# Residual part and experts in one stage by tiles, with most queries between the expert rows

## What was changed

Residual part and experts become one stage. Tile 0's queries are formed row-wise, in 4 blocks of 512 columns: block b gives the scores of section b. Block 0 comes between mix products 1 and 2, block 1 after mix product 3, blocks 2 and 3 between the expert products of sections 0 and 1. The 16 hp of tiles 1 to 3 are formed as columns (384 wide) from pair step 24, halfway through section 1, on. The query weights have a buffer of their own, `m.wq`, and are read twice, 1 MB at a time. VectorE picks section 0 between the residual tiles 1 and 2. TensorE, ScalarE and VectorE have the sections with query work written out instead of looped. The expert sums use 4 PSUM banks instead of 8.

```diff
-QUERY_SLOT = 0
 PAIRS = PEER_HEADS
+ROW_BLOCKS = 4
+QUERY_UNITS = ROW_BLOCKS + HP
...
 def load_query_weights(m, sp, a, layer, pair):
-    sp.dma_start(query_weights(m, pair),
-                 feature_major(a["peer_wq"][layer])[:, :, pair * 2 * P:(pair + 1) * 2 * P]).then_inc(m.query_weights_landed[pair % 2], 16)
+    half = pair % 2
+    sp.dma_start(m.wq[:, :, half * 2 * P:(half + 1) * 2 * P],
...
-def residual(nc, m, a, layer):
-def experts(nc, m, a, layer):
+def residual_and_experts(nc, m, a, layer):
...
-    queries = [(hp, 0, 1) for hp in range(4)] + [(hp, 1, TT) for hp in range(4)] + [(hp, 0, TT) for hp in range(4, HP)]
...
+    done = layer * QUERY_UNITS
+    row_steps = {2: 0, 3: 14}
+    column_steps = 24
+    unrolled = 6
+    def scores_needed(section):
+        return done + (section + 1 if section < ROW_BLOCKS else min(QUERY_UNITS, ROW_BLOCKS + 4 * (section - ROW_BLOCKS + 1)))
...
-        query = sb("query", [P, 2, SEQ])
+        m.wq = sb("wq", [P, KT, HALF])
...
-        ring = [weight_half(1 - QUERY_SLOT, 0), weight_half(1 - QUERY_SLOT, 1), m.mod[:, 0:2 * D], m.mod[:, 2 * D:4 * D],
-                rows_ring[:, 0, :], rows_ring[:, 1, :], weight_half(QUERY_SLOT, 0), weight_half(QUERY_SLOT, 1)]
-        slots_free = 6
+        ring = [m.mod[:, 0:2 * D], rows_ring[:, 1, :], weight_half(1, 0), weight_half(1, 1), weight_half(0, 0), weight_half(0, 1),
+                rows_ring[:, 0, :], m.mod[:, 2 * D:4 * D]]
+        first_of_weights, first_of_norm = 2, 6
...
+            for half in range(2):
+                load_query_weights(m, sp, a, layer, half)
+            sp.dma_start(ln_mix[:, 0, :], a["ln_g"][layer, 0:1, :].to_broadcast([P, D])).then_inc(m.ln_landed, 16)
+            sp.dma_start(ln_mix[:, 1, :], a["ln_b"][layer, 0:1, :].to_broadcast([P, D])).then_inc(m.ln_landed, 16)
             sp.dma_start(keys[:], a["peer_keys_t"][layer].rearrange("h d k -> d h k")).then_inc(m.keys_landed, 16)
...
+            for b in range(1, ROW_BLOCKS):
+                sp.wait_ge(m.query_ready, done + b)
+                for half in range(2):
+                    load_query_weights(m, sp, a, layer, 2 * b + half)
+            for pair in range(PAIRS):
+                sp.wait_ge(m.query_ready, done + ROW_BLOCKS + 2 * max(pair - 1, 0))
                 load_query_weights(m, sp, a, layer, pair)
-            sp.wait_ge(m.query_ready, done + len(queries))
+            sp.wait_ge(m.query_ready, done + QUERY_UNITS)
...
-                if n == slots_free:
-                    pool.wait_ge(m.query_ready, done + len(queries))
+                if n == first_of_weights:
+                    pool.wait_ge(m.mix_out_ready, (layer + 1) * TT)
+                if n == first_of_norm:
+                    pool.wait_ge(m.tile_modulated, (layer + 1) * TT)
...
+        def residual_tile(dve, t):
+            dve.wait_ge(m.mix_out_ready, layer * TT + t + 1)
+            m.vector.link(dve, norm_tile_vector(m, dve, t, m.mod[:, 2 * D:3 * D], ln_mix, scratch_mix,
+                                                (2 * (t % 2), 2 * (t % 2) + 1), moments, stats))
+            m.vector.link(dve, dve.tensor_tensor(m.xm[:, t, :], m.x[:, t, :], m.mod[:, 4 * D:5 * D], ALU.mult))
+            dve.tensor_tensor(m.xm[:, t, :], m.xm[:, t, :], m.mod[:, 3 * D:4 * D], ALU.add).then_inc(m.tile_modulated, 1)
...
+            dve.wait_ge(m.ln_landed, 32 * (2 * layer + 1))
+            if layer == 1:
+                dve.wait_ge(m.mod_row_loaded[1], 16)
             for t in range(TT):
+                if t == 2:
+                    dve.wait_ge(m.key_scores_taken, scores_needed(0))
+                    m.select.begin(sections_before + 1)
+                    for step in range(10):
+                        select_step(dve, 0, step)
+                    select_gates(dve, 0, sections_before + 1)
+                residual_tile(dve, t)
+            def section_pairs(t, section):
+                m.select.begin(sections_before + section + 2)
+                for pair in range(pairs):
+                    dot(dve, t, section, 2 * pair)
+                    dot(dve, t, section, 2 * pair + 1)
+                    select_step(dve, section + 1, pair)
+                    if pair == 12:
+                        select_gates(dve, section + 1, sections_before + section + 2)
+            for t in range(TT):
+                if t < 2:
+                    for q in range(sections):
+                        dve.wait_ge(m.key_scores_taken, scores_needed(t * sections + q + 1))
+                        section_pairs(t, t * sections + q)
...
+            def take_query(hp):
+                act.wait_ge(m.query_ready, done + ROW_BLOCKS + hp + 1)
+                act.copy(query[:, hp % 2, 0:3, :],
+                         m.psum[:, 4 + hp % 2, 0:3 * P].rearrange("p (j k) -> p j k", j=3)).then_inc(m.query_taken, 1)
+            def take_key_scores(hp):
+                act.wait_ge(m.key_scores_ready, done + ROW_BLOCKS + hp + 1)
+                act.copy(by_tile[:, 1:TT, hp // 4, hp % 4, :],
+                         m.psum[:, 6 + hp % 2, 0:3 * P].rearrange("p (t k) -> p t k", k=P)).then_inc(m.key_scores_taken, 1)
+            def query_step(n):
+                for b, begun in row_steps.items():
+                    if n == begun + 9:
+                        take_query_rows(b)
+                    if n == begun + 11:
+                        take_query_turned(b)
+                    if n == begun + 13:
+                        take_row_scores(b)
+                hp, place = divmod(n - column_steps, 4)
+                if 1 <= hp <= HP and place == 1:
+                    take_query(hp - 1)
+                if 1 <= hp <= HP and place == 3:
+                    take_key_scores(hp - 1)
...
+            norm_tile_scalar(m, act, moments)
+            transpose_tile_scalar(m, act, 0, 0, 2)
+            norm_tile_scalar(m, act, moments)
+            take_query_rows(0)
+            take_query_turned(0)
+            take_row_scores(0)
+            exponentials(sections_before + 1)
+            norm_tile_scalar(m, act, moments)
+            transpose_tile_scalar(m, act, 1, 1, 2)
+            norm_tile_scalar(m, act, moments)
+            take_query_rows(1)
+            take_query_turned(1)
+            take_row_scores(1)
+            for t in range(2, TT):
+                transpose_tile_scalar(m, act, t, t, 2)
...
+            def turn_tile(t):
+                pe.wait_ge(m.tile_modulated, layer * TT + t + 1)
+                transpose_tile_tensor(m, pe, m.xm[:, t, :], t, 2)
+            def row_product(b, k):
+                if k == 0:
+                    wait_row_weights(m, pe, layer, b)
+                    if b >= 1:
+                        pe.wait_ge(m.key_scores_taken, done + b)
+                mm = pe.matmul(m.psum[:, 6, :], m.cols[:, k, 0:P], m.wq[:, k, :], start=k == 0, stop=k == KT - 1)
+                if k == KT - 1:
                     mm.then_inc(m.query_ready, 1)
+            def turn_query(b):
+                pe.wait_ge(m.query_taken, done + b + 1)
+                for j in range(4):
+                    mm = pe.transpose(m.psum[:, 7, j * P:(j + 1) * P], query[:, 0, j, :], m.ident[:])
+                mm.then_inc(m.query_turned, 1)
+            def row_scores(b):
+                if b == 0:
+                    pe.wait_ge(m.keys_landed, 16 * (layer + 1))
+                pe.wait_ge(m.query_turned_taken, layer * ROW_BLOCKS + b + 1)
+                for j in range(4):
+                    mm = pe.matmul(m.psum[:, 6, j * P:(j + 1) * P], query[:, 1, j, :], keys[:, 4 * b + j, :], start=True, stop=True)
+                mm.then_inc(m.key_scores_ready, 1)
+            def column_product(hp, k):
+                if k == 0:
+                    wait_column_weights(m, pe, layer, hp // 2)
+                    if hp >= 2:
+                        pe.wait_ge(m.query_taken, done + ROW_BLOCKS + hp - 1)
+                mm = pe.matmul(m.psum[:, 4 + hp % 2, 0:3 * P], m.wq[:, k, hp % 4 * P:(hp % 4 + 1) * P], m.cols[:, k, P:SEQ],
+                               start=k == 0, stop=k == KT - 1)
+                if k == KT - 1:
+                    mm.then_inc(m.query_ready, 1)
+            def column_scores(hp):
+                pe.wait_ge(m.query_taken, done + ROW_BLOCKS + hp + 1)
+                pe.wait_ge(m.key_scores_taken, done + ROW_BLOCKS + max(hp - 1, 0))
+                for j in range(3):
+                    mm = pe.matmul(m.psum[:, 6 + hp % 2, j * P:(j + 1) * P], query[:, hp % 2, j, :], keys[:, hp, :], start=True, stop=True)
+                mm.then_inc(m.key_scores_ready, 1)
+            def query_step(n):
+                for b, begun in row_steps.items():
+                    if 0 <= n - begun < KT:
+                        row_product(b, n - begun)
+                    if n == begun + 9:
+                        turn_query(b)
+                    if n == begun + 11:
+                        row_scores(b)
+                hp, place = divmod(n - column_steps, 4)
```

(202 more changed lines are left out.)

33 lines of the change are left out of this document (18 added, 15 removed).

## What the kernel has to compute

```python
x = layer_norm(DN_ALPHA * x + g1 * y, ln_g[i, 0], ln_b[i, 0])
x = layer_norm(DN_ALPHA * x + g2 * peer(modulate(x, sh2, sc2), ...), ln_g[i, 1], ln_b[i, 1])

def peer(h, wq, keys, u_tab, v_tab):
    q = (xt @ wq).reshape(n_tok, PEER_HEADS, 2, PEER_DK // 2)      # wq is 1024 x 2048
    s = jnp.einsum('nhpd,hpkd->nhpk', q, keys)                     # 128 keys for each of 16 (h, p)
    ...  # top 16 of each half, top 16 of the 256 sums: idx; gate = softmax of those sums
    # for blocks of 128 tokens (xb, ib, gb):
    act = gelu(jnp.einsum('nd,nhkd->nhk', xb, u_tab[ib]))
    return jnp.einsum('nhk,nhkd->nd', gb * act, v_tab[ib])
```

## Where the time went without the edit

| what | value |
|---|---|
| median of 3 runs | 3852.28 us (3848.79 to 3859.91) |
| profiled execution: its time / its span | 3854.13 us / 3852.0 us |
| busy: PE / DVE / ACT / POOL | 79% / 58% / 27% / 34% |
| gathers: MB, share of 16 DMA engines | 1073.81 MB, 67.1% |
| expert rows, from 800 to 1000 us | 422 GB/s |
| layer 0, VectorE's residual work on one tile, from 577.19 us, with the wait for ScalarE's root in it | 10.6 us |
| layer 0, VectorE picks section 0, from 650.43 us to 668.40 us | 18.0 us |
| first gather after the scores of section 0's hp were taken | about 19 us |
| layer 0, query weights: loads, size, time to landing | 8 x 1024 KB, 5.6 us |
| layer 0, hardware queue (weights and vectors) from 560 to 860 us | 11.54 MB, 12.6% of 16 engines' time |

### One profiled run, no edit

How to read it: one execution, slowest core, us unless ns; L and a number is a source line. 1 busy time by engine, 2 the same in 40 slices (tenths; PEclk the granted TensorE clock), 3 DMA queues, 4 the chain that set the end, 5 groups by cost and what they waited for, 6 DMA issues and landing times. The chain is left out here.

```text
span 3852.0 us, 30946 instructions
## 1 busy us (share of the span) xinstructions
PE 3057.0 (79%) x7660; PEld 1291.6 (34%) x7660; DVE 2227.5 (58%) x4968; ACT 1033.5 (27%) x3087; POOL 1309.5 (34%) x1104
## 2 busy tenths in 40 slices
PE   7989678977777777777778999897777777777776
PEld 2344335432232232222223444542222223223222
DVE  4310545256666776676764343436667767677667
ACT  1010431223333333333331000123333333333332
POOL 0000110054445554445550000024545554544553
PEclk9989789999999999999998999999999999999999
DMA  9911202399999999999995110449999999999998
GB/s 343 350 58 66 59 16 64 133 415 422 422 421 422 422 408 422 422 413 418 422 422 203 66 66 11 142 188 421 422 422 421 422 422 410 422 422 414 422 422 335
DMA packets 220201, 1212.84 MB, mean 315 GB/s; under 512 B 19809, under 2 KB 36961, under 8 KB 88476
## 3 DMA queue, kind: packets, MB, share of 16 engines
q0 software_dynamic: 147456, 1073.81, 67.1%
q1 hardware_dynamic: 70336, 133.87, 9.9%
q10 hardware_dynamic: 2332, 4.22, 0.3%
HBM read 1205.51 MB, written 6.32 MB: 315 GB/s over the span
## 5 line engine op out<-in xcount | busy, mean ns | idle before, releaser
L1349 PE MATMUL psum<-weight_ring,cols 128*128 128x512 f32 x2048 | 958.3, 611 | 316.8 <-ACT cols L1297 316.8
L1209 DVE CUSTOM_DVE_ANT_0 weight_ring<-weight_ring,xm_rows 128x1024 f32<-128x1024 f32 x512 | 628.1, 1228 | 515.4 <-DMA weight_ring<-in_peer_uv,current 377.3
L1169 POOL DMA_INDIRECT weight_ring<-in_peer_uv,current x480 | 588.7, 1227 | 610.0 <-PE psum L1349 536.2
L1349 PEld LDWEIGHTS psum<-weight_ring,cols 128*128 128x128 f32 x2048 | 373.0, 192 | 902.7 <-ACT cols L1297 525.3
L1349 PE MATMUL psum<-rows_ring,cols 128*128 128x512 f32 x1024 | 473.0, 605 | 160.5 <-ACT cols L1297 160.5
L1349 PE MATMUL psum<-mod_rows,cols 128*128 128x512 f32 x1024 | 472.8, 605 | 150.4 <-ACT cols L1297 150.4
L1289 ACT ACTIVATE dots<-dots 128x2 f32<-128x2 f32 x512 | 104.1, 203 | 1662.3 <-DVE dots L1209 1662.3
L1209 DVE CUSTOM_DVE_ANT_0 mod_rows<-mod_rows,xm_rows 128x1024 f32<-128x1024 f32 x256 | 313.3, 1225 | 165.2 <-DMA mod_rows<-in_peer_uv,current 140.3
L1209 DVE CUSTOM_DVE_ANT_0 rows_ring<-rows_ring,xm_rows 128x1024 f32<-128x1024 f32 x256 | 310.7, 1224 | 157.6 <-DMA rows_ring<-in_peer_uv,current 137.9
L1169 POOL DMA_INDIRECT mod_rows<-in_peer_uv,current x240 | 300.7, 1253 | 290.6 <-PE psum L1349 252.6
L1169 POOL DMA_INDIRECT rows_ring<-in_peer_uv,current x240 | 284.9, 1187 | 298.1 <-PE psum L1349 257.6
(11 more groups left out here) (210 smaller groups left out, 2598.8 us busy)
## 6 DMA issues: line engine op xcount, KB each, us to landing
weight_ring<-in_mod_w SPq DMA_DIRECT2D x12, 2048.0 KB, 14.3
front_ring<-in_mod_w SPq DMA_DIRECT2D x12, 2048.0 KB, 14.3
weight_ring<-in_peer_wq SPq DMA_DIRECT2D x16, 1024.0 KB, 5.6
weight_ring<-in_hy_w_in SPq DMA_DIRECT2D x6, 2048.0 KB, 7.9
weight_ring<-in_ab_w_in SPq DMA_DIRECT2D x5, 2048.0 KB, 7.9
weight_ring<-in_peer_uv,current POOLq DMA_INDIRECT x480, 12.2
spectrum_saved<-cols ACTq DMA_DIRECT2D x16, 256.0 KB, 5.6
weight_ring<-in_ab_w_out SPq DMA_DIRECT2D x2, 2048.0 KB, 8.6
```

Source lines behind the costliest of these rows:

```text
L1169: pool.indirect_dma_start(out=ring[slot], out_offset=None, in_=table, in_offset=bass.IndirectOffsetOnAxis(ap=index, axis=0)).then_inc(m.ro ...
L1209: dve.tensor_tensor_reduce(out=u, in0=u, in1=m.xm[:, t, :], scale=1.0, scalar=0.0, op0=ALU.mult, op1=ALU.add, accum_out=dots[:, n % RING:n ...
L1349: mm = pe.matmul(m.psum[:, 2 * t + half, :], diagonal[:, slot, :], v_part[slot][:, half * HALF:(half + 1) * HALF], start=False, stop=False)
```

## Expected

The DMA queues bound the expert rows at 4.97 us a pair, TensorE the pairs with queries at about 5.5. Gaining 109 us and giving back 44 nets 65 a layer, twice 130: 3722 us, range 3675 to 3785.

## Timing with the edit

New time over old: 0.9639, so faster.

The changed kernel takes 3715.57 us, median of 4 runs (3713.05 to 3719.19), against 3853.72 us for the kernel before (4 runs, 3848.79 to 3859.91). The ratio is 0.9639, 95% interval 0.9628 to 0.9651: 138 us less. The profiled execution spans 3715.1 us.

The account below looks back on a forecast made before the run.

Parts of the forecast that it names:

- 109 us gained: Each layer, up to slot 8: its gather starts 114 us earlier, less some 5 us for slower filling.
- 44 given back: Each layer's expert sections: 34 us for queries between pairs of slots, about 10 us for row blocks 2 and 3.
- The new start: Start of a layer's gathers: picking section 0 ends near 625 us, residual tiles near 647, slot 8 starts near 655.
- the price of the interleaved queries: 16 hp between 64 pairs: 3.72 plus 1.54 makes 5.26 us a pair against 4.97, with waits about 5.5.
- 34 us of it stood for TensorE: 64 pairs of slots with query work: about 5.5 us a pair instead of 4.97, costing 34 us a layer.
- the bytes, for which it had 10 us: Row blocks 2 and 3, 4 MB, add about 10 us; 8 MB of column weights overlap mostly with TensorE's queries.
- The way to the slower side: About 90 pairs take 6.4 us instead of 4.97; each layer loses another 20 us, giving 3890 us; chance of slower 0.05.

## Review

### Why the prediction held, and what it had wrong

The forecast was 3722 us, from 109 us gained and 44 given back in each layer; 3715.57 us were measured, with 109.6 gained in layer 0 up to the first gather of section 1, and 40.5 given back in sections 1 to 5, which took 440.4 us instead of 400.0.

**Main cause of the outcome.** The stretch in which TensorE formed queries while the DMA queues lay mostly idle (DMA share 0.35 from 669 to 760 us) is gone. The ninth gather of a layer (slot 8, the first that needs a freed place) starts at 653.09 us instead of 768.59, and the queries are formed beside gathers that keep the DMA queues full. With the same kernel but the remaining query work put ahead of the expert rows, it starts at 789.24 us and the kernel takes 3902.47 us, 187 more than the changed kernel: the whole gain, and more, goes away without the overlap, though the merged stage and the early pick are still there. That they are worth something beside the overlap is likely and was not run: the first gather comes 46.8 of the 115.5 us earlier (622.50 instead of 669.33), and the rest is the shorter way from there to slot 8.

**The new start.** Forecast from the order of the work: picking done near 625 us, last residual tile near 647, slot 8 near 655. Measured: first gather 622.50, first dot product 643.26, slot 8 653.09. This step was right, since all of it is durations that the trace had (10.6 us a residual tile, 18 us for the pick) put end to end.

**What sets the price of the interleaved queries.** This is the step that failed, though its size came out near. The prediction took TensorE's 3.72 us a pair, added 1.54 for the queries, got 5.26 and let TensorE bound the sections, with the column weights' DMA time hidden under it. But these busy times overlap where nothing waits. Back to back, pairs without queries start 3.43 us apart in the kernel before (770.16 and 773.60 us), an hp with its scores takes 5.83 us and not 6.16, and with the queries in TensorE needs 4.89 us a pair in the changed kernel, less than the gathers' 4.97. From the kernel before, two hp and two pairs:

```profile
655.60 5.33 PE L1319 MATMUL psum<-cols,weight_ring 128*128 128x384 f32 x16
660.77 0.83 PE L1332 MATMUL psum<-keys,query 128*128 128x128 f32 x6
661.43 5.33 PE L1319 MATMUL psum<-cols,weight_ring 128*128 128x384 f32 x16
...
770.16 3.60 PE L1349 MATMUL psum<-mod_rows,cols 128*128 128x512 f32 x8
773.60 3.60 PE L1349 MATMUL psum<-rows_ring,cols 128*128 128x512 f32 x8
```

With half the column products left out the sections 3 to 5 of layer 0 still took 86.59, 86.67 and 84.47 us, against 86.51, 86.50 and 86.58. With the column weights not loaded (other experts are then fetched, of the same size) they took 80.49, 84.16 and 82.10, and the kernel 54 us less. So the DMA time of reading the query weights again is most of what stretches these sections. In sections 1 to 5 of the changed kernel the queue of weights and vectors moved 10.45 MB in 6.8% of 440.4 us: 30 of the 40.5 us given back, at 2.9 us for each MB. The eight column loads are 8.4 MB of it, the last of row block 3 is 1.0 MB, and the vectors of the last layer norm are another 1.05 MB, which the kernel before loaded at 759 us, in its idle stretch. TensorE stands 2% behind this limit, and passes it at a tile change: with the column weights not loaded section 4 still took 84.16 us.

**What was left out.** TensorE stood still in section 1 for 6.31 and 11.82 us, because weights that land in 5.6 us on idle queues took 25 to 46 beside the gathers. The ring of 8 places then fills, and the DMA rate falls to 363 GB/s. The prediction had no such stops. They cost less than they last, as the gathers already in the queues go on: about 5 us of DMA time lay idle in the five sections.

The time of a section, from GpSimd's mark at its start to the next one, must be read with this in mind. Section 1 took 100.07 us instead of 79.89, half of the 40.5 us, and section 2 80.76 instead of 80.56, yet section 2 carried two column loads like those behind it, and its queues were full:

```profile
q0 software_dynamic: 4319, 31.46, 94.3%
q1 hardware_dynamic: 1935, 1.97, 7.1%
```

This is from 810.07 to 890.83 us. The marks are issues and not landings. The one at 810.07 us stands late, behind the second stop, and GpSimd caught up in section 2, in which 31.46 MB of gathers were moved, where section 3 moved 33.87. The queues then held more, and section 5 moved 35.10 MB.

That 44 us forecast came so near to 40.5 is luck: 34 us of it stood for TensorE, where leaving out half the products gave nothing back, and the bytes, for which it had 10 us, took 30.

**Range.** The way to the slower side, 6.4 us a pair over some 90 pairs, did not come about: sections 1 to 5, 80 pairs, took 5.51 us a pair (440.4 us). Section 1 alone came near it, with 100.07 us in layer 0 and 101.35 in layer 1, 6.3 a pair.

### What to carry to other kernels

When one stage is bound by DMA and the one ahead of it by TensorE, weaving the second's products between the first's rows gains the idle stretch, here 110 us a layer, less the transfer time of what is read again for it, here 30 of the 40.5 us given back, as long as TensorE's back-to-back time per step stays under the transfer's. Take that time from a stretch without waits, not from busy time divided by steps. Charge every byte that is read again, or that moves out of the idle stretch, at the price of the full DMA rate or somewhat above it. Expect small-row loads to land much later than on idle queues; issuing them earlier, or with longer rows, should take away the stops. Rows of 2 KB instead of 1 KB took away TensorE's wait before row block 3; earlier issue was not tried.

### What the runs showed of the hardware

A hardware queue that competes with gathers gets its turns by packets, not by bytes. Beside gathers of 8 KB rows, 2080 packets of 1 KB went with 2542 packets of the gathers' queue in 50 us, and 1040 packets of 2 KB with 1303 in 28 us, nearly the same ratio (1.22 and 1.25). With rows of 1 KB 2.10 MB landed in 45.6 us (46 GB/s), with rows of 2 KB in 27.6 us (76 GB/s), while both queues together moved 413 and 414 GB/s. The Trainium skill says in "DMA: Bandwidth & Descriptors", section "Queues, rings and completion order", that each DMA engine goes round the queue rows with work at packet granularity, and that a packet typically holds 9 to 17 descriptors. The traces agree with turns by count; the packets counted here are single rows (2.10 MB in 1040 of them), and how many of them go in one turn no run shows.

The same bytes also cost more queue time in short rows: 2.10 MB of weights took 12.2% of 50 us with rows of 1 KB, 2.9 us for each MB, and 19.5% of 28 us with rows of 2 KB, 2.6 us for each MB. The gathers of 8 KB rows took 2.4 us for each MB (18.55 MB in 89.9% of 50 us).
